# The homes of TensorE's operands in SBUF, moved to bases of multiples of 512 bytes

## The diff under test

Fillers are put into the stack, small tiles are gathered in front, and `head`, `rstd2`, `wd_raw` and `result` get other homes. `h_own` and `mix` get rows of 144 elements (of 132 and 130), `h2` and `h2_norm` rows of 256 (of 130). No instruction of TensorE, no wait and no order changes.

```diff
-WD_ROOM = 10900
+NARROW, BROAD = 144, 256
+WD_ROOM = 10808
+HEAD_ROOM = 3200
...
-        ident = sb("ident", [P, P])
-        mean_all = sb("mean_all", [P, P])
-        mean_group = sb("mean_group", [P, P])
+        eps = sb("eps", [P, 1])
+        rstd_col = sb("rstd_col", [P, NT])
+        final_ss = sb("final_ss", [P, 4])
         NPAR = KT + 5 * NJ + 3 * 2 * NI
         params = sb("params", [P, NPAR])
...
-        head = sb("head", [P, FIRST + KT])
-        g1 = head[:, FIRST:FIRST + KT]
+        sb("to_line0", [P, 40])
+        ident = sb("ident", [P, P])
+        mean_all = sb("mean_all", [P, P])
+        mean_group = sb("mean_group", [P, P])
         mean_parts = sb("mean_parts", [P, P], F32R)
-        eps = sb("eps", [P, 1])
         rstd = sb("rstd", [P, S])
-        rstd_col = sb("rstd_col", [P, NT])
-        rstd2 = sb("rstd2", [P, OWN])
+        h_own_rows = sb("h_own", [P, KT, NARROW])
+        h_own = h_own_rows[:, :, 0:WIDE]
+        mix_rows = sb("mix", [P, KT, NARROW])
+        mix = mix_rows[:, :, 0:OWN]
         x_own = sb("x_own", [P, KT, WIDE])
-        h_own = sb("h_own", [P, KT, WIDE])
-        mix = sb("mix", [P, KT, OWN])
-        final_ss = sb("final_ss", [P, 4])
         V = sb("V", [P, NT, DA])
+        sb("to_line3", [P, 96])
...
                 wv_lo = sb("wv_lo", [P, WV_RING, DA], F32R, values)
+                sb("head_room", [P, HEAD_ROOM], F32, values)
+                head = sb("head", [P, FIRST + KT], F32, values)
+                g1 = head[:, FIRST:FIRST + KT]
...
             marker = sb("marker", [P, 1], F32, mixer)
+            sb("to_line4", [P, 56], F32, mixer)
             a_ring = sb("a_ring", [P, A_RING, KT, P], F32, mixer)
...
-        xm = sb("xm", [P, KT, OWN])
-        h2 = sb("h2", [P, KT, OWN])
+        h2_rows = sb("h2", [P, KT, BROAD])
+        h2 = h2_rows[:, :, 0:OWN]
...
-        h2_norm = sb("h2_norm", [P, KT, OWN])
+        h2_norm_rows = sb("h2_norm", [P, KT, BROAD])
+        h2_norm = h2_norm_rows[:, :, 0:OWN]
+        wd_raw = sb("wd_raw", [P, WD_RING, D])
         a_hi = sb("a_hi", [P, NI, P], F32R)
         a_lo = sb("a_lo", [P, NI, P], F32R)
+        xm = sb("xm", [P, KT, OWN])
+        rstd2 = sb("rstd2", [P, OWN])
...
-        result = sb("result", [P, D])
-        wd_raw = sb("wd_raw", [P, WD_RING, D])
+        result = h_own_rows[:, :, :].rearrange("p k t -> p (k t)")[:, 0:D]
+        sb("to_line7", [P, 88])
         wd_hi = sb("wd_hi", [P, WD_RING, D], F32R)
```

More of the change, by code:

```diff
@@ L636, in _ @@
                 act.wait_ge(down_full, hf + 1)
-                squares = (h2, h2_norm)[hf].rearrange("p k t -> p (k t)")[:, 0:HALF]
+                squares = (h2_rows, h2_norm_rows)[hf].rearrange("p k t -> p (k t)")[:, 0:HALF]
                 act.activation(squares, down_banks[hf], ACT.Square, scale=float(D) ** -0.5,
@@ L758, in _ @@
                 elif s[0] == "pick":
-                    diagonal = mix.rearrange("p k t -> p (k t)")[:, 0:S].rearrange("p (t q) -> p t q", q=P)
+                    diagonal = mix_rows.rearrange("p k t -> p (k t)")[:, 0:S].rearrange("p (t q) -> p t q", q=P)
                     picked = link(dve.tensor_tensor(diagonal, rstd[:, :].rearrange("p (t q) -> p t q", q=P),
```

## What the kernel has to compute

```python
h = rmsnorm(x, norm1_g)
q, k, v, gate_b, gate_c, u = jnp.split(h @ w_in, 6, axis=-1)        # 512 wide each
attn = group_rmsnorm(dilated_attention(q * 64 ** -0.5, k, v), attn_out_g, 8)
y = group_rmsnorm(gate_b * causal_dwconv(gate_c * u, mix_conv_w), conv_out_g, 8)
x = x + jnp.concatenate([attn, y], -1) @ w_out
up = causal_dwconv(rmsnorm(x, norm2_g) @ ffn_up, ffn_conv_w)         # 2 x 2816
gate, val = jnp.split(up, 2, axis=-1)
x = x + (jax.nn.silu(gate) * val) @ ffn_down
return rmsnorm(x, final_norm_g)
```

## Where the time went without the edit

| | before |
|---|---|
| median of three runs | 273.8 us |
| profiled execution, its own time | 273.98 us |
| span of the profiled execution (slowest core) | 272.2 us |
| spans of the 8 cores | 271.5 to 272.2 us |
| granted TensorE clock, mean of the cores | 0.995 to 0.998 |
| TensorE matmul busy | 265.4 us (98%) |
| TensorE weight load busy | 238.2 us (88%) |
| VectorE busy | 160.9 us (59%) |
| ScalarE busy | 98.0 us (36%) |
| idle of TensorE from 0 to 6 us | 0.99 us |
| from 6 to 265 us | 0.57 us |

### One profiled run, no edit

One profiled execution on the slowest core, in us unless ns is written; L12 is line 12 of the kernel. 1 busy time (PEld: TensorE's weight loads), 2 busy tenths in 40 slices (PEclk: granted clock), 3 DMA queues, 4 the chain that ended last, 5 costly groups with the idle time before them and its releaser, 6 DMA issues.

```text
span 272.2 us, 4918 instructions; the slowest of 8 cores (271.5 to 272.2 us)
## 1 busy us (share of the span) xinstructions
PE 265.4 (98%) x1958; PEld 238.2 (88%) x1958; DVE 160.9 (59%) x390; ACT 98.0 (36%) x196; POOL 5.7 (2%) x20
## 2 busy tenths in 40 slices
PE   8999999999999999999999999999999999999992
PEld 8788888888787887799999999999999999999981
DVE  2696661475553425552421569997777777777772
ACT  2885360421130302342413643343323224223263
POOL 2000000032000000000000000000000000000000
PEclk9999999999999999999999999999999999999997
DMA  6999999094221050699999899999999999333002
GB/s 163 290 265 248 314 337 304 34 308 138 59 75 73 0 154 2 164 302 328 331 334 352 239 312 318 292 358 332 327 296 339 339 332 308 126 90 143 0 0 81
DMA packets 17015, 59.94 MB, mean 220 GB/s; under 512 B 1888, under 2 KB 2272, under 8 KB 16864
## 3 DMA queue, kind: packets, MB, share of 16 engines
q1 hardware_dynamic: 16704, 59.16, 68.6%
q10 hardware_dynamic: 288, 0.46, 0.5%
HBM read 59.08 MB, written 0.52 MB: 219 GB/s over the span
## 4 chain that ended last, share of the span: by engine, by line
PE 93%; DMA 2%; DVE 1%; ACT 1%; issue 1%; SPq 0%; ACTq 0%
PE score L951 29%; PE bank L951 15%; PE bank L887 8%; PE bank L888 7%; PE bank L889 7%; PE score L887 2%; PE bank L912 2%; PE bank L916 2%; PE bank L913 2%; PE score L888 2%; PE score L889 2%; PE score L912 2%; DMA x_raw<-in_xt 2%; PE score L916 2%; PE score L913 2%; PE bank L1046 2%
## 5 line engine op out<-in xcount | busy, mean ns | idle before, releaser
L951 PEld LDWEIGHTS score<-h_norm,b_early 128*128 128x128 f32 x320 | 37.2, 190 | 0.6
L951 PE MATMUL score<-h_norm,b_early 128*128 128x130 f32 x320 | 37.4, 274 | 0.0
L669 DVE TENSOR_TENSOR wd_lo<-wd_raw,wd_hi 128x1024 fp32r<-128x1024 f32 x21 | 25.6, 1218 | 0.0
L547 ACT ACTIVATE act_z<-z_g 128x128 f32<-128x128 f32 x22 | 6.8, 310 | 49.3 <-DVE z_g L716 49.3
L514 ACT ACTIVATE wd_hi<-wd_raw 128x1024 fp32r<-128x1024 f32 x22 | 22.9, 1043 | 0.0
L951 PEld LDWEIGHTS bank<-h_norm,b_early 128*128 128x128 f32 x160 | 18.6, 190 | 0.3
L887 PE MATMUL bank<-wd_hi,a_hi 128*128 128x512 f32 x44 | 18.9, 429 | 0.0
L951 PE MATMUL bank<-h_norm,b_early 128*128 128x130 f32 x160 | 18.7, 274 | 0.0
L888 PE MATMUL bank<-wd_lo,a_hi 128*128 128x512 f32 x44 | 17.3, 393 | 0.0
L889 PE MATMUL bank<-wd_hi,a_lo 128*128 128x512 f32 x44 | 17.2, 392 | 0.0
L887 PE MATMUL bank<-h_hi,wk_hi 128*128 128x512 f32 x40 | 16.1, 402 | 0.0
(11 more groups left out here) (201 smaller groups left out, 525.1 us busy)
## 6 DMA issues: line engine op xcount, KB each, us to landing
b_early<-in_wb SPq DMA_DIRECT2D x37, 512.0 KB, 13.4
wd_raw<-in_wd SPq DMA_DIRECT2D x22, 512.0 KB, 9.9
b_late<-in_wb SPq DMA_DIRECT2D x15, 512.0 KB, 13.6
a_ring<-in_wa SPq DMA_DIRECT2D x8, 512.0 KB, 7.1
b_early<-in_wa SPq DMA_DIRECT2D x8, 512.0 KB, 15.4
x_raw<-in_xt SPq DMA_DIRECT2D x7, 512.0 KB, 5.7
wk_raw<-in_wk SPq DMA_DIRECT2D x4, 512.0 KB, 5.6
bias<-in_bias SPq DMA_DIRECT2D x1, 2048.0 KB, 10.2
```

The costliest lines, as they stand in the source:

```text
L547: act.activation(act_z[:, i % 2, :], z["g"][:, i % 2, :], ACT.Silu).then_inc(silu_done, 1)
L669: dve.tensor_tensor(wd_lo[:, n], wd_raw[:, n], wd_hi[:, n].bitcast(F32), ALU.subtract).then_inc(wd_made, 1)
L951: ins = pe.matmul(p, tile[:, k, :], rhs(k), start=first and k == ks[0], stop=last and k == ks[-1])
```

## Measured

The kernel needs nearly the same time, 0.46% less.

| | before | after |
|---|---|---|
| median of the runs | 273.86 us (273.71 to 273.94, 4 runs) | 272.59 us (272.46 to 272.71, 4 runs) |
| ratio | | 0.9954, 95% interval 0.9938 to 0.997 |
| profiled execution: its time, longest span | 273.98, 272.2 us | 272.71, 270.2 us |
| longest span, median of the runs | 271.9 us (11 runs) | 270.0 us (4 runs) |
| time beyond the longest span, median | 1.8 us | 2.6 us |

The kernel is 1.27 us (0.46%) faster. The spans fell by more, 1.9 us: the time that an execution takes beyond the span of its slowest core rose by some 0.7 us.

What follows compares the result with a forecast made beforehand. TensorE was taken to bound the kernel almost everywhere, so only closer matmul starts could pay. V 1.3, down 0.3 and plain float32 0.3 us summed to 1.9 us, for 271.9 us, 8 times in 10 between 270.7 and 273.3.

Steps and rivals of the forecast that it cites:

- V: 1.3 us: V projection's 192 matmuls and four of the sum of squares: starts reach 226.7 ns, giving back 196 x 6.6 ns.
- The home and not contention: V and K projections: the tiles' home modulo 512, not contention with ScalarE or DMA engines, sets the spacing of starts.
- K unchanged: K projection: its operands already lie at 0 modulo 512 and its spacing is already short; no term in the sum.
- Down: 0.3 us from the homes of its own operands: Down projection, operands at 480 and 416: starts go from 229.2 to 226.7 ns, 132 x 2.5 ns = 0.3 us.
- Plain float32: 0.3 us: Plain float32 matmuls: little expected from closer starts, 0.3 us.
- All of it on the path: Whole kernel: the three terms' 1.9 us all come off the time, giving 271.9 us.
- The strongest way to a slower kernel: Equal bases make reads and writes meet more; V gains nothing, a thousand float32 records lose 1 ns each: 274.8 us; slower 0.06.

Runs made afterwards that it cites:

- `h_off_line`: Kernel after, with `h_hi`, `h_lo` and `a_ring` moved from 0 to 288 modulo 512; 274.84 us, ratio to the kernel before 1.003.
- `two_fillers`: Kernel before, with fillers bringing `wv_hi`, `wv_lo`, `wd_hi` and `wd_lo` to 0 modulo 512, `a_hi` and `a_lo` staying at 416; 272.86 us, ratio 0.9967.
- `wv_map`: Kernel after, with the slots of `wv_hi` at 32, 224, 416 and of `wv_lo` at 64, 256, 448 modulo 512; 273.52 us in one execution.
- `homes_too`: Kernel before, with `wv`, `a` and `wd` operands at 0 modulo 512, `head` and `result` at the full change's homes; 272.29, 272.56 and 272.60 us, ratio 0.9946.
- `pitch_back`: Kernel after, with rows of `h2` and `h2_norm` 130 elements apart instead of 256 in the same tiles; 271.96, 272.32 and 272.57 us, ratio 0.994.
- `weights_back`: Kernel after, with `b_early` back at 384 and `b_late` back at 224 modulo 512, other operands kept on multiples of 512; 272.32 us, ratio 0.9946.

## Afterwards

### Why the prediction came out as it did

Forecast were 271.9 us, with a range from 270.7 to 273.3; the kernel took 272.59.

**The cause of the measured gain.** In the long rows of these kernels, float32r matmuls of 512 columns started every 226.7 ns where both operands lay on multiples of 512 bytes (V and K of the kernel after), and every 233.1 to 233.9 ns where one of them lay at 224, 288 or 416 behind such a multiple (V before, V and K of `h_off_line`, down of `two_fillers`). The homes that the prediction names are those of the program of before; in that of after all these tiles lie at 0. In the kernel before, the moving operand of the V projection lay at 224. With that tile alone moved, the 168 matmuls of V's last seven slices went from 39.20 to 38.10 us and the kernel from 273.87 to 273.02 us, against 272.59 us with the whole change. With the operand `h` moved off its line in the kernel after, V paid 39.21 us again, K rose from 55.69 to 56.79 us, and the kernel took 274.84 us.

**V: 1.3 us, right.** It gave back 1.12 us in seven of its eight slices, and by the same distance some 0.16 us in the first, where the waits for the first data scatter by more than that. The term rests on two stages of one trace with the same shape of matmul, with 24 starts in 5.60 us, 233.3 ns each, and the earlier trace rows with 24 in 5.44 us, 226.7 each.

**The home and not contention, right for V.** With the V operands alone moved, the tiles beside them that the other engines read and write (`x_raw`, `sum_parts`, `x_sq`, `wv_raw`) were still at 224, and V ran at 226.7 ns. And K slowed to 233.3 ns with `h` at 288, though `h` was last written 14 us before K began. In the trace of before, V's starts were 233.3 ns apart in each of its last seven slices (from 12.76 us on), with ScalarE busy 4.62 of 5.60 us in the first of them and not at all in the sixth, and a busy share of the DMA engines of 0.93 to 1.02 in the first six and 0.25 in the seventh; K's 24 starts from 58.37 to 63.81 us were 226.7 ns apart with a share of 0.80.

**K unchanged, nearly right.** It gained 0.05 us. In the kernel before, its first eight starts took 231.5 ns on average behind the sum of squares, whose operands lay at 224 and 288; in the kernel after they take 226.7.

**Down: 0.3 us from the homes of its own operands, wrong in mechanism and too small in the trace.** The stage in which the up and the down projection take turns gained 0.63 us, of which 0.47 us lie between the starts of the float32r matmuls and 0.16 us between those of the plain ones. The step that failed is that each matmul pays for its own operands alone. With `wd`, `a` and the V operands on their lines and no other operand of TensorE moved, down took 92.10 us, as before (92.08): behind each 32 plain matmuls six float32r ones follow, and past the first they started every 224 to 236 ns. Only with the plain matmuls' operands on their lines too did the stage fall to 91.45 us. With `wd` on its line and `a` at 416 it even rose, to 92.46 us. Taking the rows of `h2` and `h2_norm` back to 130 elements cost the whole kernel after 0.63 us of the stage, taking the weights `b_early` and `b_late` back to 384 and 224 cost 0.38. Of the weights it was those at 384 alone: behind the ones at 224 the float32r matmuls still started every 226.7 ns. Why 384 disturbs what follows and 224 doesn't stays open.

**Plain float32: 0.3 us, about right.** No run shows a source for this term, a guess at how far their distance could shrink. The runs showed this: their mean distance in the up projection went from 111.9 to 111.6 ns, 0.2 us for some 600 of them, most of it the 0.16 us above. That the two forecast terms, 0.3 us for down and 0.3 for these, come to the 0.63 us of the stage is luck: one of them had the wrong mechanism. What their homes are worth beside that is paid by the float32r matmuls behind them.

**All of it on the path, the step of the sum that failed.** The prediction took 1.9 us off the time. The longest spans did fall by 1.9 us, from 271.9 to 270.0. The time fell by 1.27, since the executions took 2.6 us beyond the longest span where those of before took 1.8. What makes this 0.7 us stays open. The trace begins and ends with the span and can't show it. It is not the home of `head` or of `result` by itself: with both moved in the kernel before, beside the operands of V and down, an execution took 1.8 to 2.2 us beyond its span. It was there in the two variants of the kernel after that moved the operands of V, or `h`, off their lines (about 2.5 us), and smaller in those that took the weights or the rows of `h2` back (2.1 and 1.8 us). So the 0.4 us between the V operands alone (273.02 us) and the whole change (272.59) can't be laid on the down projection: kernels without its gain took 272.3 to 273.0 us, on both sides of the whole change, and the interval of each overlaps that of the whole change.

**The strongest way to a slower kernel,** that tiles on equal bases would meet more often and cost V its gain and each plain matmul 1 ns, did not happen: V has the gain and the plain ones are 0.3 ns closer, and no run shows such meetings.

### What to carry to other kernels

Where TensorE is full, read the distance of starts, not the busy time, stage by stage for the same shape: here two stages of one kernel, at 233.3 and 226.7 ns, differed by 3%, a toll that no idle time shows. Try both operands of float32r matmuls of 512 columns on multiples of 512 bytes per partition; for V one filler of 288 bytes was the whole price, and it gave 0.85 of the 1.27 us. With the operands of the plain matmuls between them there too, the stage of up and down took 0.6 us less in the traces, which no run shows in the time. Whether multiples of 64, 128 or 256 would do was not tried one by one. Moving only one operand of a pair can make it worse (down went from 92.08 to 92.46 us), so look at the trace again after each. And compare times as well as spans: a gain in the span need not all arrive.

### What the runs showed of the hardware

- The toll of a float32r matmul of 512 columns off its line, on 226.7 ns: 6.6 ns with the moving operand at 224 (V before) or 288 (K in `h_off_line`), 6.7 ns with the stationary one at 288 (V in `h_off_line`, 39.21 us against 38.08 for 168 starts), 7.2 ns with it at 416 (down in `two_fillers`, 233.9 ns). With both off (stationary at 416, moving at 480) it was only 2.5 ns. With the moving operands in pairs of homes (32 and 64, 224 and 256, 416 and 448, `wv_map`) the means were 5 to 7 ns.
- It outlasted its cause: eight starts of K before, behind the sum of squares, and nine starts of down in `homes_too`, behind plain float32 matmuls, all with both operands at 0, ran at 231 ns on average, and those behind them at 226.7 at once. In the kernel after, groups of K still show it behind small plain matmuls (four starts at 230 ns).
- Plain float32 matmuls of 130 columns hardly felt it (111.9 ns before, 111.6 after), but with the rows of their moving operand 130 elements apart (`pitch_back`, 111.9 ns) they started at uneven distances, 110 to 115 ns, and with rows of 256 elements (after) at 110 to 112. The home of their weights made no such difference (111.65 ns in `weights_back`).
- Plain float32 matmuls with weights at 384 slowed the float32r matmuls behind them (229.9 ns on average in `weights_back`), those with weights at 224 didn't (226.7).
